# Attention's quarters ahead of its remainders, and the turned values in the keys' buffer

**Trace summary.** How to read it: one execution, slowest core, us unless ns; L and a number is a source line. 1 busy time by engine, 2 the same in 40 slices (tenths; PEclk the granted TensorE clock), 3 DMA queues, 4 the chain that set the end, 5 groups by cost and what they waited for, 6 DMA issues and landing times. The chain is left out here.

```text
span 1203.0 us, 22049 instructions
## 1 busy us (share of the span) xinstructions
PE 1073.4 (89%) x7126; PEld 895.8 (74%) x7126; DVE 845.6 (70%) x1234; ACT 639.0 (53%) x1008; POOL 482.3 (40%) x303
## 2 busy tenths in 40 slices
PE   4899989999978988999999738999999999999995
PEld 4898988989967645766667626878777788788873
DVE  4797846564356556555554387888787888889987
ACT  5522111166532355544444226778776788788854
POOL 1131211122000225101121114878775788789960
PEclk9999989999977999999999959999999999999988
DMA  7216334332033720001111684688999878877453
GB/s 264 82 44 75 108 94 126 104 114 71 21 72 73 299 94 1 18 37 53 54 71 70 239 301 160 216 262 311 310 381 370 277 264 279 261 261 217 109 163 158
DMA packets 89495, 194.97 MB, mean 162 GB/s; under 512 B 9265, under 2 KB 32049, under 8 KB 88769
## 3 DMA queue, kind: packets, MB, share of 16 engines
q1 hardware_dynamic: 82800, 169.91, 41.3%
q0 software_dynamic: 6624, 24.12, 8.5%
HBM read 220.60 MB, written 31.51 MB: 210 GB/s over the span
## 5 line engine op out<-in xcount | busy, mean ns | idle before, releaser
L2277 PE MATMUL ps<-split 128*128 128x512 f32 x1728 | 417.6, 398 | 17.8 <-DVE split L2375 10.2
L2277 PEld LDWEIGHTS ps<-split 128*128 128x128 f32 x1728 | 321.6, 190 | 95.6 <-DVE split L2375 15.8
L2323 ACT CAST split<-weights 128x1024 fp32r (+1 forms) x288 | 298.1, 1052 | 103.2 <-PE ps L2277 90.5
L2375 DVE TENSOR_TENSOR split<-weights,split 128x1024 fp32r<-128x1024 f32 x216 | 300.0, 1442 | 46.3 <-ACT split L2323 45.2
L480 PE MATMUL ps<-xsplit,wsplit 128*128 128x384 f32 (+2 forms) x1440 | 243.2, 327 | 2.9 <-POOL wsplit L252 2.9
L2220 POOL TENSOR_TENSOR split<-weights,split 128x1024 fp32r<-128x1024 f32 x72 | 203.2, 2823 | 96.7 <-ACT split L2323 96.0
L480 PEld LDWEIGHTS ps<-xsplit,wsplit 128*128 128x128 f32 x1440 | 229.7, 192 | 4.1 <-POOL wsplit L252 3.3
L252 POOL TENSOR_TENSOR wsplit<-mem,wsplit 128x1024 fp32r<-128x1024 f32 x22 | 57.1, 2594 | 251.2 <-ACT wsplit L335 251.2
L1605 DVE TENSOR_REDUCE sml<-ps 128x1 f32<-128x1040 f32 (+7 forms) x64 | 46.6, 769 | 54.2 <-PE ps L1785 54.2
L1722 ACT COPY mem<-ps 128x512 f32<-128x512 f32 (+3 forms) x48 | 21.5, 481 | 113.3 <-PE ps L1804 75.4
L1548 POOL TENSOR_TENSOR sml<-sml 128x4 f32<-128x4 f32 x8 | 8.1, 1015 | 156.2 <-DVE sml L1626 156.2
(11 more groups left out here) (434 smaller groups left out, 1641.4 us busy)
## 6 DMA issues: line engine op xcount, KB each, us to landing
weights<-in_w_down SPq DMA_DIRECT2D x26, 2048.0 KB, 15.8
weights<-in_w_gate SPq DMA_DIRECT2D x50, 1024.0 KB
weights<-in_w_up SPq DMA_DIRECT2D x50, 1024.0 KB
mem<-in_w_in SPq DMA_DIRECT2D x22, 512.0 KB, 4.3
mem<-in_x SPq DMA_DIRECT2D x10, 512.0 KB, 3.8
mem<-in_w_out SPq DMA_DIRECT2D x1, 4096.0 KB, 15.3
h_d<-mem SPq DMA_DIRECT2D x8, 512.0 KB, 2.6
xn_d<-mem SPq DMA_DIRECT2D x8, 512.0 KB, 2.6
```

The lines of the kernel that those rows point to most:

```text
L2277: mm = nc.tensor.matmul(ps[:, bank + h, :], x, w[place % RING][:, 512 * h:512 * h + 512], start=(k == 0 and p_ == 0), stop=(k == n - 1 and ...
L2323: nc.scalar.copy(WH[place % RING], raw(kind, k, q)).then_inc(wh_ready, 1)
L2375: nc.vector.tensor_tensor(WL[place % RING], raw(kind, k, q), WH[place % RING].bitcast(F32), ALU.subtract).then_inc(wl_dve, 1)
```

**Starting point.**

| what | before |
|---|---|
| median of 3 executions | 1205.26 us (1199.12 to 1207.63) |
| the profiled execution's own time | 1204.86 us |
| its span in the trace | 1203.0 us |
| TensorE matmul busy | 1073.4 us (89%) |
| VectorE busy | 845.6 us (70%) |
| ScalarE busy | 639.0 us (53%) |
| GpSimd busy | 482.3 us (40%) |
| TensorE's granted clock, mean | 0.958 |

**Computes.**

```python
def _gla_chunk(state, q, k, v, log_f):            # HGRN, one chunk of 64 tokens
    cum = jnp.cumsum(log_f, axis=2)
    ...
    scores = jnp.einsum('bhtd,bhsd,bhtsd->bhts', q, k, decay)
    out = jnp.einsum('bhts,bhsv->bhtv', scores, v) + jnp.einsum('bhtd,bhdv->bhtv', q * jnp.exp(cum), state)
    ...

def diff_attention(zq, zk, zv, ...):
    ...
    for qs, qe in bounds:
        s = jnp.einsum('bqhcd,bkhcd->bhcqk', q[:, qs:qe], k[:, :qe]).astype(f32) * scale
        p = jax.nn.softmax(jnp.where(causal, s, MASK_VALUE), axis=-1)
        a = p[:, :, 0] - lam * p[:, :, 1]
        outs.append(jnp.einsum('bhqk,bkhv->bqhv', a.astype(v.dtype), v[:, :qe]))
    o = rms_norm(jnp.concatenate(outs, axis=1), subln_g) * (1.0 - lam_init)
    ...

mixed = jnp.concatenate([y_ssm, y_rec, y_att], axis=-1)
h = h + mixed @ w_out[layer]
h = h + hier_moe(rms_norm(h, norm_ffn_g[layer]), ...)
```

**Modification.** Three things change. The turned values' first half `VP[0]` changes places with HGRN's turned keys `KT` and key levels `KE1`: it lies in the keys' buffer `AK`, they in the queries' buffer `AQ`. Its loads wait for the middle of the last projection group (`half_used`, when the first four of the eight input chunks have been read for the last time) and no longer for the projection's end; in turn the keys are loaded into `AK` before the queries into `AQ`. In attention TensorE takes, in each step, the transposes "t" first, then the quarter of the output projection, then the other ring entries ("o", "m", "x", "r", "s"); VectorE's early split of a tile comes one step later.

```diff
-        KT, KE1 = view(oAK, 2, 9 * P).rearrange("p a (t d) -> p a t d", t=9), view(oAK + 2 * 9 * P, NK, 256)
-        assert 2 * 9 * P + NK * 256 <= 4 * L
+        KT, KE1 = view(oAQ, 2, 9 * P).rearrange("p a (t d) -> p a t d", t=9), view(oAQ + 2 * 9 * P, NK, 256)
+        assert 2 * 9 * P + NK * 256 <= 4 * X
...
-        VP = [view(oAQ, 2, 8 * 256), take(2, 8 * 256)]
+        VP = [view(oAK, 2, 8 * 256), take(2, 8 * 256)]
+        assert 2 * 8 * 256 <= 4 * L
...
         def sp_hgrn(sp):
...
+            sp.wait_ge(half_used, NS - 1)
+            sp.wait_ge(y_stored, 32 * S5_T + 64)
+            sp_turned_v(sp, 0)
             sp.wait_ge(proj_done, NJ)
             sp.wait_ge(v_turned, NV)
-            sp.wait_ge(y_stored, 32 * S5_T + 64)
-            sp_turned_v(sp, 0)
             sp.wait_ge(u_done, 2)
             sp_turned_v(sp, 1)
...
             sp.wait_ge(o_done, 12)
+            sp.dma_start(AK, ak_d.rearrange("m p t -> p m t")).then_inc(akq_loaded, 16)
+            sp.wait_ge(sc_done, 16)
             sp.dma_start(AQ, aq_d.rearrange("m p t -> p m t")).then_inc(akq_loaded, 16)
-            sp.wait_ge(sc_done, 16)
-            sp.dma_start(AK, ak_d.rearrange("m p t -> p m t")).then_inc(akq_loaded, 16)
...
@@ dve_attention
-                if n >= 4 and n % 4 == 0 and (n - 4) // 4 < NT:
-                    dve_early_mix(dve, (n - 4) // 4)
+                if n >= 5 and n % 4 == 1 and (n - 5) // 4 < NT:
+                    dve_early_mix(dve, (n - 5) // 4)
...
@@ pe_attention
-                while r < len(ring) and step_of(*ring[r][:2]) <= n:
+                while r < len(ring) and ring[r][0] == "t" and step_of(*ring[r][:2]) <= n:
                     pe_ring(pe, r)
                     r += 1
                 if n >= 6 and (n - 6) // 4 < NT:
                     pe_out_quarter(pe, (n - 6) // 4, (n - 6) % 4)
+                while r < len(ring) and step_of(*ring[r][:2]) <= n:
+                    pe_ring(pe, r)
+                    r += 1
```

**Forecast.** The prediction took TensorE, seldom idle between 330 and 690 us, as the bound, so only gaps could be won back: 1205 - 4 (attention) - 3 (loads) = 1198 us, range 1188 to 1206.

**Effect.** Slower: a run takes 1.3% more time than it did.

| what | before | after |
|---|---|---|
| median | 1199.01 us (6 executions, 1197.48 to 1207.63) | 1214.54 us (6 executions, 1209.66 to 1224.08) |
| ratio, 95% interval | | 1.0126 [1.0088, 1.0163] |
| profiled execution, its span | 1204.86, 1203.0 us | 1209.66, 1207.8 us |
| first logits, on TensorE | 417.7 us | 409.6 us |
| first logits to last router product | 270.6 us | 285.2 us |

The kernel became slower by 1.3%, some 15 us. HGRN ends sooner, attention takes 14.6 us longer.

The account below looks back on a forecast made before the run.

Parts of the forecast that it names:

- What the products waited for: Attention on TensorE: a 2.9 us output quarter covers the attend products' waits for ScalarE's copies, 6.8 us; about 5 us back.
- Net 4 us in attention: Attention: about 5 us back from the attend products' waits, less 1 us for later remainder transposes and VectorE's later early split.
- the later remainders: Attention: remainder transposes (m) end closer to the quarter reading their split; 1 us given back, together with VectorE's later early split.
- The later early split: Attention on VectorE: a cost, within the 1 us given back for it and the later remainder transposes together.
- The way to the other side: Stalls stay and late remainders hold up each of eight tiles' third quarter by 1 us; then about 1210 us.
- The loads: HGRN: if the values' first-half loads cause TensorE's 6.8 us of stalls in the first unit's scores, about 3 us come through.
- the wait for the second half: HGRN: the turned values' second half still starts loading after the first scores and holds TensorE 3.2 us.
- The exchange of the keys' and queries' loads: Loads before attention: moves nothing, since either way a 2 MB load comes last, after the last scores.
- The sum: Whole kernel: 1205 - 4 (attention) - 3 (loads) = 1198 us.

**Why the prediction was wrong.**

**The main cause.** The new attention order took the attend products out of the gap between two users of the same PSUM banks. A tile's first two output quarters overwrite the two banks from which VectorE still has to add the tile before to the residual, so the first of them waits. VectorE gets to this behind a combine, two maxima and the means, 4.0 us after the logits end (490.77 to 494.79 in one step). The attend products, 2 us of work in that step that needs nothing of this, used to stand there (in later steps fewer of them, with 0.64 us of router products); with them moved behind the quarter, TensorE waited 17.9 us in seven first quarters where it had waited 4.6 in five. Shown three ways: attention's new order alone, with the buffers and loads as before, made the kernel slower by 1.5% (1216.96 us, ratio 1.0146); the whole change with only the first quarter in its old place was faster than before (1194.72 us, 0.9946); and with the residual added ahead of the maxima, everything else as changed, those waits were gone and the kernel took 1187.8 us (0.9885).

**What the products waited for: right.** The forecast was that a quarter covers the attend products' waits for ScalarE's copies, about 5 us. They fell from 6.8 to 0.9 us. Much of that wait only moved: where it is gone, VectorE waits for the attend products instead, and the transposes for VectorE (the second loss below).

**Net 4 us in attention: the step that failed.** The forecast asked what would cover the moved work, and not what the moved work had covered. It gave back 1 us for the later remainders and VectorE's later early split and found attention 4 us shorter; attention became 14.6 us longer. The trace before held the sign: TensorE stood at the first product of a quarter five times, 4.6 us, with no releaser named, each up to 1.1 us. A wait that shows even with 2 us of cover grows when the cover goes: from 0.70 to 2.76 us at the first of these steps, and by 1.2 to 2.9 us at all seven, two of which had shown no wait before, 13.3 us in all.

The later early split was counted as a cost and was a gain. In its old place VectorE's first early split waited 4.35 us for ScalarE and held up the combine behind it, and TensorE's transposes stood 4.11 us; with the split a step later they stood 0.33 us at that place. No run moved the split alone; TensorE's order does not differ in that step.

The Trainium skill's page "PSUM — Partial Sum Buffer", section "PSUM bank collisions raise a hardware error", says that a bank shared by two engines has to be guarded by a semaphore, since the hardware does not arbitrate. The kernel has such a guard, and the trace agrees that it sets the start: the quarter began 0.10 us behind the residual in both kernels.

**The way to the other side: the right sort, the wrong quarter.** It was forecast that late remainders might hold up each tile's third quarter by 1 us. Third quarters waited 2.5 us in all (0.41, 0.68 and 1.45, in late tiles); it was the first quarters, by 2.6 us each (17.9 / 7), and for the residual. That this way's 1210 us came near the measured 1214.5 is luck.

**A second loss, not forecast.** VectorE's combine of a job writes a buffer that the copy of the attend products two jobs back still reads. With those products last in the step, the combine started late in nearly every step, and the transposes waited for it 6.8 us in 16 waits, where before it was 1.0 us without the one wait of 4.1 that the early split made. With four buffers in place of two these waits were gone, the waits at the first product of a quarter stayed (18.6 us), and the kernel took 1209.78 us (1.0067, interval 1.0021 to 1.0113).

**The clock, not forecast.** Behind a first quarter's wait of 2.76 us the granted clock was 0.52 for the next 3.2 us, so at 1.2 of its two levels of 1.2 and 2.4 GHz for most of it, and the mean over attention fell from 0.99 to 0.96; TensorE's busy time there grew by 4.2 us. It did not fall each time: behind three of the seven waits the clock stayed at 1.00, behind the other four it was 0.72 to 0.74 over the next 6 us. With attention's new order alone it fell behind all seven, and with the residual added ahead of the maxima, and so without the waits, behind no first quarter. The Trainium skill's page "TensorE: Matmul & The Clock Gate", section "HAM oscillation — how this bites in real kernels", tells of a kernel in which a wait for a DMA in every tile throttles the clock, so that the next tile starts slowly. The trace agrees for four of the seven waits, 0.52 behind that one, with VectorE in the place of the DMA.

**The loads: near the size forecast, but not by the forecast's way, and too small to be told from nothing.** The forecast was 3 us, the part of 6.8 us of stalls within the scores that comes through when the values' loads no longer run beside them. With the loads alone the kernel took 1197.45 us, ratio 0.9982 with an interval from 0.9956 to 1.0008. In the traces, from HGRN's first transposes to the first logits, the two kernels with the old loads took 77.1 and 74.5 us and the five with the new ones between 71.6 and 73.3. But TensorE's waits in that stretch hardly differ: 12.0 and 12.5 us in the two, 10.6 to 12.4 in the five. In the changed kernel the second stall within the scores shrank from 3.25 us to 1.36, two others of 0.32 and 0.96 us came, and the wait for the second half rose from 3.2 to 3.7 us, as forecast. What shrank is TensorE's busy time, 65.7 and 62.5 us at a mean clock of 0.80 and 0.89 with the old loads, 60.2 to 62.4 us at 0.86 to 0.91 with the new; whether the loads raised the clock is not shown. Nor do the stalls need the loads: in the kernel before the DMA engines were busy 0.73 of the first stall and 0.04 of the second, and in the changed kernel, with a first stall of 3.19 us, 0.04. So the size came near by luck. The exchange of the keys' and queries' loads held up nothing: in both kernels TensorE goes on to the first logits without a wait.

**The sum.** Its base, 1205 us, was the median of three executions; six gave 1199.0. Attention was missed by 18.6 us (4 shorter forecast, 14.6 longer in the trace), and that alone turns the forecast gain into the loss.

**What to carry to other kernels.**

Before work is moved in an engine's order, ask what it covered where it stood: list each later instruction's guards, above all those of a buffer or bank about to be overwritten, and see when the reader is done. A short wait with no releaser at the instruction behind the moved work says that a guard is already late there; here five such waits, and two that had not shown at all, grew by 1.2 to 2.9 us each when the cover was taken away. The cheaper cure may lie on the other engine: here the reader of the banks had idle time earlier in its step, and moving its 1.3 us there turned the ratio of 1.0126 into 0.9885.

**What the runs showed of the hardware.**

Releasers can be missing where an instruction has several guards. The wait at the first quarter, which the residual releases by the run that moved it, is put down to "issue" in every trace that has it. The Trainium skill's page "Perfetto Trace Analysis", section "Identifying Dependency Chains", says that an instruction waiting for several engines may have separate semaphore instructions ahead of it; here the source lists four such waits ahead of a first quarter, and no row here shows which of them the profile dropped.

TensorE stalled within HGRN's scores at places where the program waits for nothing: in the trace before after 77 of the first scores' 128 matmuls (3.36 us) and 127 matmuls later (3.25 us). The small loads of the turned values ran in the first of these and need not run for it. With them issued some 11 us sooner the first stall stayed (3.19 us), with the DMA engines busy 0.04 of it where it had been 0.73; the second was 1.36 us, at a DMA share of 0.00 where it had been 0.04. With the loads alone moved the first was 3.55 us, the second was gone, and one of 0.68 us came later.

What does go with these stalls is the loading of instructions. From the first stall to the second TensorE ran 127 recorded matmuls and 128 weight loads, and in the kernel with the loads alone moved 381 and 382, about three times as many, lay between two stalls. The queue that the profile calls "instruction" moved 45 packets of some 16 KB in the whole kernel before (0.74 MB), and in five of the traces, each of twelve stalls in HGRN of 0.7 to 4.6 us ended some 2.2 to 3.2 us after such a packet had begun (in the kernel before, the first packet at about 346.4 us and the stall's end at 349.62; the second at about 354.0 and 356.81). So the cause may be that TensorE had run through the instructions it held. No run tested it.
